# Sampled-attention value loads moved beside the key loads, one sequence at a time

## The diff under test

A value unit now is one sequence's 1 MB (four tokens to a row of 8 KB), so there are 32 of them. Six 1 MB buffers take the place of the old ones: two of them lie where prompt scores come later. Units 0 to 11 of the values run inside blocks 4 to 6, two beside two key units in each half block; 12 to 15 follow block 6. The key units are stretched to the end of block 6, with the choice of blocks, the rotations and the copies of probabilities placed between VectorE's transposes. After block 6 come prompt scores, retention's transposes and scores, values 16 to 23, prompt attention, the retention outputs and values 24 to 31. A matmul of a value unit covers 32 columns of the array, that of its sequence; before, four sequences alternated in neighbouring instructions.

```diff
+        K_HOME = [u % 4 if u < 16 else (u - 16) % 3 for u in range(K_UNITS)]
+        V_HOME = [(4, 5, 3)[w % 3] if w < 12 else (1, 2, 0, 3)[w % 4] for w in range(V_UNITS)]
+        K_PARTS = (3, 3, 3, 3, 3, 2, 2, 2, 2, 2, 2, 2, 2, 1)
+        V_PARTS = (0, 0, 0, 0, 0, 0, 0, 0, 2, 2, 2, 2, 2, 2)
-        UNITS_IN = (3, 3, 3, 3, 3, 4, 3, 3, 4, 3, 0, 0, 0, 0)
...
 # TensorE
+            def v_unit(w):
+                g, q, s = w // 16, w // 4 % 4, w % 4
+                if s == 0:
+                    pe.wait_ge(*mark[f"pt{w // 4}_read"])
+                pe.wait_ge(v_in[V_HOME[w]], 16 * loads(V_HOME, w))
+                for r in range(4):
+                    last = mm(psum[NS * s:NS * (s + 1), 6 + g, :],
+                              pt_sb[:, q % 2, r * P + s:(r + 1) * P:4],
+                              raw[V_HOME[w]][:, 512 * r:512 * (r + 1)], start=False,
+                              stop=q == 3 and r == 3, skip_group_check=True)
+                last.then_inc(v_used, 1)
...
-                for x in range(2):
-                    pe.wait_ge(v_in[x], 64 * (v + 1))
-                    for r in range(2):
-                        for s in range(4):
-                            j = 2 * x + r
-                            last = mm(psum[NS * s:NS * (s + 1), 6 + g, :],
-                                      pt_sb[:, v % 2, j * P + s:(j + 1) * P:4],
-                                      v_raw[:, x, s, 512 * r:512 * (r + 1)], start=False,
-                                      stop=q == 3 and j == 3, skip_group_check=True)
-                    last.then_inc(v_used, 1)
...
 # in prompt_part(b, tile), after each of its 8 matmuls
+                    for u in range(k_first + k_count * k // KC, k_first + k_count * (k + 1) // KC):
+                        k_unit(u)
+                    for u in range(v_first + v_count * k // KC, v_first + v_count * (k + 1) // KC):
+                        v_unit(u)
...
 # after block 6 and the prompt scores
+            values(12, 16)
+            pe.wait_ge(rot_done, 2)
...
+            p_transposes(4)
+            evacuated(rt)
...
+            own_values(1, po)
+            values(16, 20)
+            p_transposes(5)
+            o_transposes(0)
+            values(20, 24)
             pe.wait_ge(p_probs, 1)
...
+            p_transposes(6)
+            sample_state(0)
+            values(24, 28)
...
+            p_transposes(7)
             sample_state(3)
+            values(28, 32)
...
 # VectorE
+            k_transposes(1, 18)
...
             choose(0)
+            k_transposes(18, 23)
+            evacuate_own(0)
+            k_transposes(23, 25)
             rotate(rot_q, mark["z3"])
+            k_transposes(25, 28)
+            rotate(rot_k, mark["z4"])
+            k_transposes(28, K_UNITS)
+            choose(1)
+            dve.wait_ge(v_used, 12)
             causal = const("causal")
...
 # GpSimd
+            for u in range(19):
+                k_load(u)
+            pool.wait_ge(v_rows_ready, 1)
+            for w in range(3):
+                v_load(w)
+            for u in range(19, 24):
+                k_load(u)
+            for w in range(3, 11):
+                k_load(w + 21)
+                v_load(w)
+            for w in range(11, 16):
+                v_load(w)
...
             pool.wait_ge(*mark["block6"])
+            for w in range(16, 24):
+                v_load(w)
...
 # SyncE
-            wait_all(sp, mark["prompt_t"])
+            wait_all(sp, mark["prompt_o"])
             sp.dma_start(state.rearrange("p s h v -> p (s h) v"),
```

More of the change, by code:

```diff
@@ L196, in build_kernel @@
         x_sb = at(DN + 4096, TILES, D)
-        pt_prompt = at(DN, 24, P)
         s_prompt = at(12288, 24, P)
+        pt_prompt = s_prompt
         rq_t = at(DN, RH, TOK)
         rk_t = at(DN + 1152, RH, TOK)
[L201 to L204, removed]
+        q_dec = at(DN + 3072, 2, RH, P)
+        z_rg = at(DN + 4096, TILES, 512)
+        z_rv = at(DN + 5632, TILES, 512)
+        turn_2 = at(DN + 7168, TILES, RH, 64)
         KV = DN + 8192
@@ L221, in build_kernel @@
         pm = at(cur, 64); cur += 64
-        page_all = at(cur, SEQS * PAGES).bitcast(I32)
-        v_rows = at(cur, SEQS, PAGES // 2).bitcast(U32); cur += SEQS * PAGES
+        page_all = at(cur, SEQS * PAGES).bitcast(I32); cur += SEQS * PAGES
+        v_rows = at(cur, SEQS, PAGES // 4).bitcast(U32); cur += SEQS * PAGES // 4
         cmp = at(cur, 2, 8, 8); cur += 128
-        v_raw = at(KV, 2, 4, 2 * 512)
-        k_raw = at(KV, 4, 4 * 512)
+        raw = [at(KV + 2048 * i, 4 * 512) for i in range(4)] + [at(12288 + 2048 * i, 4 * 512) for i in range(2)]
         HT = cur; cur += 2304
@@ L246, in build_kernel @@
         k_rows = at(MX + D + 256, 2 * PAGES).bitcast(U32)
-        v_rows_new = at(MX + D + 288, SEQS, PAGES // 2).bitcast(U32)
         turn_1 = at(MX, TILES, RH, 64)
@@ L328, in build_kernel @@
         ck = t["cache_k"][0].rearrange("n (b r) h d -> (n b) (r h d)", r=4)
-        cv = t["cache_v"][0].rearrange("n (b r) h d -> (n b) (r h d)", r=2)
-        n_phys = cv.shape[0] // 64
+        cv = t["cache_v"][0].rearrange("n (b r) h d -> (n b) (r h d)", r=4)
+        n_phys = cv.shape[0] // 32
         BLOCKS = [4, 5, 6, 0, 1, 2, 3]
@@ L340, in build_kernel @@
         win_in = [sem(f"win_in{i}") for i in range(3)]
-        v_in = [sem(f"v_in{i}") for i in range(2)]
+        v_in = [sem(f"v_in{i}") for i in range(6)]
         k_in = [sem(f"k_in{i}") for i in range(4)]
@@ L394, in build_kernel, with loads, last_in @@
         K_UNITS = 2 * PAGES
-        V_SETS = PAGES
-        UNITS_IN = (3, 3, 3, 3, 3, 4, 3, 3, 4, 3, 0, 0, 0, 0)
-        assert sum(UNITS_IN) == K_UNITS
+        V_UNITS = 2 * PAGES
+        K_HOME = [u % 4 if u < 16 else (u - 16) % 3 for u in range(K_UNITS)]
+        V_HOME = [(4, 5, 3)[w % 3] if w < 12 else (1, 2, 0, 3)[w % 4] for w in range(V_UNITS)]
+        K_PARTS = (3, 3, 3, 3, 3, 2, 2, 2, 2, 2, 2, 2, 2, 1)
+        V_PARTS = (0, 0, 0, 0, 0, 0, 0, 0, 2, 2, 2, 2, 2, 2)
+        assert sum(K_PARTS) == K_UNITS
+        def loads(homes, n):
+            return homes[:n + 1].count(homes[n])
+        def last_in(homes, home, n):
+            return max((m for m in range(n) if homes[m] == home), default=None)
         @block.tensor
@@ L454, in k_unit @@
                 g, n = u // PAGES, u % PAGES
-                bank = (4, 6)[u // 4 % 2]
+                bank = 4 + u // 4 % 2
                 pe.wait_ge(k_trans, u + 1)
@@ L467, in k_unit @@
                 last.then_inc(k_scored, 1)
+            def v_unit(w):
[9 more added lines that the diff above has]
+                last.then_inc(v_used, 1)
             def prompt_part(b, tile):
-                units = UNITS_IN[2 * b + tile]
-                first = sum(UNITS_IN[0:2 * b + tile])
+                part = 2 * b + tile
+                k_first, k_count = sum(K_PARTS[0:part]), K_PARTS[part]
+                v_first, v_count = sum(V_PARTS[0:part]), V_PARTS[part]
                 pe.wait_ge(win_in[b % 3], 16 * (b // 3 + 1))
@@ L481, in prompt_part @@
                         n = A.filled(last)
-                    for u in range(first + units * k // KC, first + units * (k + 1) // KC):
+                    for u in range(k_first + k_count * k // KC, k_first + k_count * (k + 1) // KC):
                         k_unit(u)
+                    for u in range(v_first + v_count * k // KC, v_first + v_count * (k + 1) // KC):
+                        v_unit(u)
                 return n
@@ L489, in slot_transposes, with p_transposes, own_transposes, own_values @@
                                    COLS[tile]) for tile in range(TILES)]
+            def p_transposes(v):
+                g, q = v // 4, v % 4
+                pe.wait_ge(probs_ready, g + 1)
+                n = transposes(A, [s_raw[:, g, 512 * q + r:512 * (q + 1):4] for r in range(4)])
+                mark[f"pt{v}"] = (a_full, n)
+                mark[f"pt{v}_read"] = (a_empty, n)
+            def own_transposes(g):
+                pe.wait_ge(own_probs, g + 1)
+                V.wait_empty(pe)
+                tr(psum[0:NS, V.bank(), 0:P], own_s[:, g, :], ident)
+                pe.wait_ge(o_recip, g + 1)
+                for s in range(4):
+                    last = mm(psum[NS * s:NS * (s + 1), V.bank(), P:P + 1], ident[:, s::4], sm[:, g, 50:51],
+                              start=True, stop=True)
+                return V.filled(last)
+            def own_values(g, n_own):
+                pe.wait_ge(own_ready, 1)
+                pe.wait_ge(d_empty, n_own)
+                pe.wait_ge(mvs_ready, 1)
+                for s in range(4):
+                    mm(psum[NS * s:NS * (s + 1), 6 + g, :], pt_own[0:NS, g, s::4],
+                       mv_s[0:NS, :], start=True, stop=False, skip_group_check=True)
+            def values(first, last):
+                for u in range(first, last):
+                    v_unit(u)
+            def o_transposes(g):
+                pe.wait_ge(o_norm, g + 1)
```

(248 more changed lines are left out.)

## The computation

```python
mq, mk, mv = ...                     # from rmsnorm(x) @ w_in, 7 blocks of 512 columns
# sampled sequences, one at a time: q (4, 8, 64)
k_past = ck[pages].reshape(2048, 8, 64); v_past = cv[pages].reshape(2048, 8, 64)
k_all, v_all = concat([k_past, kn]), concat([v_past, vn])
k_mean = mean over blocks of 256 keys;  gate = q . k_mean;  top 3 past blocks and the own one are kept
o = softmax(q . k * 64**-0.5 over the kept keys) @ v
# prompt: the same attention over its own keys; both: retention on the other 4 blocks of columns
hres = x + concat(norm(ret_o) * silu(rg), o) @ w_out
y = rmsnorm(hres + moe(rmsnorm(hres)))          # 402 MB of expert weights in f32
```

## Baseline

| What | Value |
|---|---|
| Median of three runs | 1306.44 us (1304.67 to 1308.49) |
| Profiled execution, its time | 1308.33 us |
| Its span | 1306.5 us |
| Granted TensorE clock, mean | 0.968 |
| PE busy | 1208.9 us (93%) |
| VectorE (DVE) busy | 384.7 us (29%) |
| DMA, mean over the span | 383 GB/s, 500.64 MB |
| Chain that ended last | PE 58%, DMA 26%, DVE 7%, issue 5% |

### Profiler output for the unedited kernel

The page is one execution under the profiler, slowest core; times in us unless marked ns, Lnnn a source line. Parts: engine busy times, 40 slices in busy tenths (PEclk is TensorE's granted clock), DMA queues, the critical chain, the costliest instruction groups (busy, mean ns, idle before and its releaser), DMA issues.

```text
span 1306.5 us, 17338 instructions
## 1 busy us (share of the span) xinstructions
PE 1208.9 (93%) x7218; PEld 516.5 (40%) x7218; DVE 384.7 (29%) x551; ACT 232.4 (18%) x528; POOL 118.8 (9%) x117
## 2 busy tenths in 40 slices
PE   4999978579799999999999999999999999999996
PEld 3455435234544343443434344343434334343431
DVE  4999972115321111121111121111111221111113
ACT  3021232112411110111111021111101111120102
POOL 2222344472000000000000000000000000000000
PEclk9999999789779999999999999999999999999998
DMA  8999867985959999999999999999999999999993
GB/s 343 384 350 364 328 207 240 333 303 174 388 230 415 428 427 429 428 429 429 427 429 428 430 429 427 429 428 428 429 427 430 428 428 429 427 430 427 427 427 131
DMA packets 56315, 500.64 MB, mean 383 GB/s; under 512 B 6328, under 2 KB 6608, under 8 KB 27600
## 3 DMA queue, kind: packets, MB, share of 16 engines
q1 hardware_dynamic: 41840, 430.55, 78.7%
q0 software_dynamic: 14432, 69.47, 14.5%
HBM read 495.29 MB, written 4.72 MB: 383 GB/s over the span
## 4 chain that ended last, share of the span: by engine, by line
PE 58%; DMA 26%; DVE 7%; issue 5%; ACT 2%; POOL 1%; SPq 0%; POOLq 0%; DVEq 0%; ACTq 0%
DMA arena<-w_gate_up 23%; PE psum L890 22%; PE psum L921 13%; PE psum L822 6%; DVE arena L1290 5%; PE psum L828 2%; PE psum L671 2%; PE psum L840 2%; PE psum L563 2%; DMA arena<-cache_v,arena 2%; PE psum L478 2%; PE psum L852 2%; POOL arena L1755 1%; PE psum L859 1%; ACT arena L979 1%
## 5 line engine op out<-in xcount | busy, mean ns | idle before, releaser
L890 PE MATMUL psum<-arena 128*64 128x512 f32 x2048 | 453.6, 597 | 17.1 <-DMA arena<-w_gate_up 17.1
L890 PEld LDWEIGHTS psum<-arena 128*64 128x64 f32 x2048 | 144.2, 137 | 323.4 <-issue 284.0
L921 PE MATMUL psum<-arena 128*64 128x512 f32 x1024 | 229.3, 601 | 0.7 <-issue 0.7
L1609 DVE TENSOR_SCALAR arena<-psum 128x512 f32<-128x512 f32 x32 | 22.1, 692 | 694.4 <-PE psum L890 694.4
L979 ACT ACTIVATE arena<-psum 64x512 f32<-64x512 f32 (+3 forms) x185 | 94.1, 510 | 389.1 <-PE psum L921 187.0
L921 PEld LDWEIGHTS psum<-arena 128*64 128x64 f32 x1024 | 71.7, 138 | 135.0 <-issue 133.2
L1290 DVE STREAM_TRANSPOSE arena<-arena 128x2048 f32<-128x2048 f32 x32 | 121.2, 3911 | 3.7 <-PE psum L464 1.9
L478 PE MATMUL psum<-arena 128*128 128x512 f32 x224 | 108.3, 622 | 0.5 <-ACT arena L979 0.4
L1197 ACT ACTIVATE arena<-arena 128x512 f32<-128x512 f32 x32 | 20.2, 631 | 453.0 <-DVE arena L1609 453.0
L979 ACT ACTIVATE arena<-psum,arena 128x128 f32<-128x128 f32 (+2 forms) x182 | 53.7, 397 | 180.6 <-PE psum L478 125.9
L822 PE MATMUL psum<-arena 128*128 128x128 f32 x512 | 80.2, 302 | 1.3 <-DVE arena L1531 1.3
(11 more groups left out here) (213 smaller groups left out, 643.2 us busy)
## 6 DMA issues: line engine op xcount, KB each, us to landing
arena<-w_gate_up SPq DMA_DIRECT2D x128, 2048.0 KB, 29.7
arena<-w_down SPq DMA_DIRECT2D x64, 2048.0 KB, 34.2
arena<-w_in SPq DMA_DIRECT2D x7, 2048.0 KB, 25.4
arena<-w_out SPq DMA_DIRECT2D x2, 2048.0 KB, 11.0
out<-arena SPq DMA_DIRECT2D x4, 512.0 KB, 2.9
out<-arena POOLq DMA_DIRECT2D x1, 2048.0 KB, 12.9
arena<-x_prompt SPq DMA_DIRECT2D x2, 512.0 KB, 5.0
arena<-cache_v,arena POOLq DMA_INDIRECT x64, 6.1
```

The lines of the kernel that those rows point to most:

```text
L890: last = mm(psum[64 * g:64 * (g + 1), b, :], xt[:, 2 * kk + m, lhs], gate_slot[slot][:, m, c:c + 512], start=False, stop=kk == 3 and m == ...
L921: last = mm(psum[64 * g:64 * (g + 1), 2, :], at_sb[:, m, SLOTS * q:SLOTS * (q + 1)], down_slot[slot][:, m, 512 * g:512 * (g + 1)], start=q ...
```

## Timing with the edit

The kernel now needs 2.1% more time.

The changed kernel took 1335.01 us (median of 10 runs, 1331.82 to 1340.41), the kernel before 1307.09 us beside it. The ratio is 1.0212, with a 95% interval of 1.0186 to 1.0238. The forecast was 1283 us, in a range of 1262 to 1306.

What follows compares the result with a forecast made beforehand. Key units (VectorE, TensorE) bind up to 150 us, nothing is full from 150 to 309, and experts stream by DMA from 371. Gains of 15 and 16 us less 8 make 23 us: 1283 us, range 1262 to 1306.

Steps and rivals of the forecast that it cites:

- the price of a value unit: TensorE's value matmuls: a one-sequence unit costs 1.74 us, 32 units 56 us against 31, some 25 us more.
- the charge of 8 us to the path: Added TensorE time of value units: part falls into waits that are there anyway, 8 us lengthens the path.
- Block 6 earlier by 16 us: End of the key stage: block 6 ends near 195 us, not 211, from gaps of 150 to 211 us.
- Value waits down by 15 us: Value line before the experts: about 15 of the 24.9 us of waits for gathers vanish.
- The strongest way to the other side: Value units at the lower clock, plus stalls among four in-order engines: about 1318 us; chance of slower 0.17.
- What the stages ahead of the experts save ends the kernel that much earlier: Experts from 371 us stream at DMA share 0.98, so whatever the front saves ends the kernel that much earlier.

## Looking back

### Why the prediction was wrong

**The main cause.** The change made each value unit one sequence's, so its four matmuls all go to the same 32 of TensorE's 128 columns, and they run one after the other: 3.42 us a unit. Before, matmuls of four sequences stood next to each other and ran side by side, eight of them in 1.93 us. The value matmuls' busy time rose from 38.7 to 93.8 us, in a stretch where TensorE became the limit (105.77 of 107 us busy in blocks 4 to 6). With the matmuls of two sequences alternating, and all loads and the order of the other work as in the change, the kernel took 1306.09 us instead of 1335.01; the kernel before took 1309.24 beside it. With one sequence's four matmuls first in those same pairs it took 1329.06 us.

**The step that failed: the price of a value unit.** The prediction saw that a unit can't overlap its own matmuls, priced the unit at 1.74 us and all 32 at 56 us, some 25 us more than before. The unit takes 3.42 us, or 109 us for 32 by themselves. It had divided 13.93 us by 32 records and taken a record for a matmul; the code has 16 matmuls there, and each f32 matmul leaves two records. Halving the count doubles the price (0.87 us a matmul), and the value row's own x256 said so: the program before has 16 sets of 8 value matmuls, which is 128. For the same reason its "sixteen matmuls" in 1.93 us were eight. Measured, the value line grew by 55.1 us (93.8 - 38.7), more than twice the 25. The price alone doesn't turn the sign: 109 us in place of 56 are 78 us more than before, and with the same share of it on the path (8 of 25) the sum would still have forecast about 1300 us.

**The step that turned the sign: the charge of 8 us to the path.** The prediction let most of the added time, 17 of 25 us, fall into waits that were there anyway. But 12 of the 32 units were moved to where TensorE had no slack: between 27 and 150 us it had been busy for 116.45 of 123 us before the change. There 3.42 us a unit is 3.42 us of path, 41 us for twelve. With three of the four matmuls of every unit left out, these twelve are some 31 us shorter (0.84 us each), and block 6 ended 29.5 us earlier, at 204.2 us and not 233.7. VectorE, which the prediction named first as the binding engine (120.91 of those 123 us), ended up waiting 41.5 us for TensorE's scores. Both had been nearly full, and the one that got the added work became the limit.

**Block 6 earlier by 16 us.** The prediction let block 6 end near 195 us, with VectorE's idle time between 150 and 211 us as the source of the gain. It ended 24 us later (233.7 against 209.7): TensorE was what mattered. Even with three of four value matmuls left out, a step of four projection matmuls, a key unit and the rest of a value unit took 5.48 us of TensorE work without a gap (3.63 + 1.01 + 0.84), and TensorE was busy for 75.78 of the 77 us from 127 to 204. That end at 204.2 is some 5 us of gain, not 16.

**Value waits down by 15 us.** Right, and too modest: the waits for gathers fell from 24.9 to 0.8 us. Part of that is the slower TensorE itself: when the value matmuls got cheaper, some of the waits returned, 5.0 us with alternating pairs, 7.8 with one matmul of four.

**The strongest way to the other side.** The prediction named 1318 us, by the lower clock and by stalls between engines. The direction came true for another reason. The mean granted clock was 0.972 after and 0.968 before, and in blocks 4 to 6 it was 0.97. As for stalls, TensorE was idle for only 1.2 us of blocks 4 to 6, where the loss arose.

**What the stages ahead of the experts save ends the kernel that much earlier.** Right, with the sign turned: the experts took 935.6 us in both traces, and the 29.8 us by which they started later are the 29.9 us of the span.

The Trainium skill, "TensorE: Matmul & The Clock Gate", Part 3 on packing small matmuls, says that matmuls on different column groups run at the same time, with 2.38 times the speed for three groups. This case agrees: two sequences alternating take 3.42 us for eight matmuls, where one takes 3.42 for four.

What stays open: why the order brought so little of its gain once the matmuls alternated (1306.09 us, where 1283 was forecast). In the changed kernel's chain VectorE's choice of blocks stands between the last key unit and the prompt scores (229 to 236 us), and VectorE's work stands ahead of a sampled state (321.7 to 330.6 us). TensorE had other work for most of that time: it was idle for 1.1 us in the first place and 2.7 us in the second. These places are read from the trace and weren't tried.

### What to carry to other kernels

When a load is recut into units of another shape, look at the order of the matmuls that the new unit forces: narrow outputs (32 columns) need neighbours on other columns, here after two matmuls at the latest, and a unit that holds a single column group (the 32 columns that one matmul covers) takes that away. Before dividing a row's time by its count, compare the count with the loops of the code; here one f32 matmul was two records. And moving waiting work into a stage where the waited-for engine is also nearly full trades a wait for a longer stage.

### What the runs showed that was not expected

Two matmuls in a row on the same 32 columns did not hold up matmuls on other columns; four in a row did. Sixteen matmuls of four sequences at full granted clock:

| Order | us |
|---|---|
| Alternating, four sequences (before) | 3.67 |
| Two in a row for each of four sequences (before, loops exchanged) | 3.74 |
| Alternating, two sequences at a time (the change, its units taken in pairs) | 5.44 |
| Two in a row, two sequences at a time (the same pairs) | 5.50 |
| Four in a row (the change) | 8.98 |

The rows behind the last and the second line, from the timelines of the changed kernel and of the kernel before with its loops exchanged (start us, us, engine, line):

```profile
310.76 8.98 PE L485 MATMUL psum<-arena 128*32 128x512 f32 x32
```

```profile
174.90 3.74 PE L563 MATMUL psum<-arena 128*32 128x512 f32 x32
```

One at a time, 16 matmuls of 0.855 us (a quarter of the 3.42 us of a unit) would take 13.7 us; 8.98 us are three handovers of 1.57 us less, so by this estimate a unit starts when the one ahead of it has about two matmuls left. The starts of the single records of that group in the trace say the same: the first four start one by one, the last of them 1.34 us into the group; then, at 1.77 and 1.78 us, two start side by side, while two matmuls (four records) of the first sequence are still to start. Both readings fit a TensorE that can get past about two waiting matmuls of one column group. How it does that, no run here shows. So the order of the program, which the text ahead of the prediction calls fixed, did not hold for the start of every matmul.

Part 3 of the Trainium skill's page "TensorE: Matmul & The Clock Gate" calls matmuls strictly first in, first out, with starts and ends in program order. By that rule two in a row for each of four sequences would have cost 4.3 us for eight matmuls (an estimate: five steps of 0.855 us); 1.98 us were measured, against 1.93 alternating, and with that order in the kernel before its time was 1308.77 us against 1309.24. The measurement decides.
